# Cache copies cut into pieces of about 4 KB and all issued in the gate stage

### Which function is being tuned?

```python
def _out_proj(x, oa, ob, za, zb, ga, gb, w_br_a, w_br_b, w_out, ln_g, ln_b):
    ya = oa.reshape(n, l, A_WIDTH) * jax.nn.silu(za)
    yb = ob.reshape(n, l, B_WIDTH) * jax.nn.silu(zb)
    m = jax.nn.sigmoid(ga) * (ya @ w_br_a) + jax.nn.sigmoid(gb) * (yb @ w_br_b)
    h = (DN_ALPHA * x + m @ w_out).astype(jnp.float32)
    ...                                  # LayerNorm of h

def _sample_layer(x, cache_a, caches_b, ...):
    kv_a = jnp.concatenate([cache_a, jnp.stack([ka, va], axis=2)], axis=1)
    ...
    states = [kv_a[:, -ca:]]             # cache shifted by the 8 new rows
    for (win, dil), cache, q, k, v in zip(B_PAIRS, caches_b, qb, kb, vb):
        kv = jnp.concatenate([cache, jnp.stack([k, v], axis=2)], axis=1)
        ...
        states.append(kv[:, -cb:])       # 128, 512 and 2048 rows of 512 numbers
```

### What does the change do?

Each copy is described to the DMA as an array of 16 by 4, 2 or 16 contiguous pieces (4080 bytes for the 510-row copies, 4032 for the 504-row ones, 3840 for the small ones) in place of rows. Attention issues none; each gate item of chunks 1 to 14 issues three large ones, and one or two small ones, and none is left for later.

```diff
         def bg_copy(e, c):
             nm, s, r0, n = c
-            e.dma_start(out=sst[nm][s, r0 - 8:r0 - 8 + n, :], in_=cache[nm][s, r0:r0 + n, :]).then_inc(bg_done, 16)
+            d = sst[nm].shape[2]
+            parts = 16 * (n * d // 16 // 960 if n == 120 else 16)
+            o, i = (v.rearrange("n d -> (n d)").rearrange("(a b c) -> b a c", b=16, c=n * d // parts)
+                    for v in (sst[nm][s, r0 - 8:r0 - 8 + n, :], cache[nm][s, r0:r0 + n, :]))
+            e.dma_start(out=o, in_=i).then_inc(bg_done, 16)
...
         def act_attention(e):
...
-                if op in ("P", "Z", "Z2"):
-                    piece = st["i"]
-                    if a0 + 10 <= piece < a1 - 24:
-                        if piece % 4 == 0 and big:
-                            bg_copy(e, big.pop(0))
-                        if piece % 4 == 2 and small:
-                            bg_copy(e, small.pop(0))
...
-            return big + small
-
-        def act_output(e, big):
+
+        def act_output(e):
+            big, small = list(bg_big), list(bg_small)
             for it in items:
                 q, c, b = it["q"], it["c"], it["bank"]
-                for _ in range(0 if not 2 <= it["l"] < 16 else 2 if it["p"] == 0 else 1 + (it["l"] % 3 > 0)):
-                    if big:
-                        bg_copy(e, big.pop(0))
+                if 1 <= it["l"] < 15:
+                    for todo, n in ((big, 3), (small, 2 if it["l"] < 3 else 1)):
+                        for _ in range(n):
+                            if todo:
+                                bg_copy(e, todo.pop(0))
...
-            for c in big:
-                bg_copy(e, c)
+            assert not big and not small
```

More of the change, by code:

```diff
@@ L908, in act_attention @@
         def act_attention(e):
-            big, small = list(bg_big), list(bg_small)
-            a0, a1 = G["A"]["first_piece"], G["A"]["end_piece"]
-            piece = 0
             for st in steps:
@@ L1026, in act_program @@
             e.wait_ge(nb_set, 1)
-            big = act_attention(e)
-            act_output(e, big)
+            act_attention(e)
+            act_output(e)
         def dve_attention(e):
```

### What does the profiler show before the change?

How to read it: one execution, slowest core, us unless ns; L and a number is a source line. 1 busy time by engine, 2 the same in 40 slices (tenths; PEclk the granted TensorE clock), 3 DMA queues, 4 the chain that set the end, 5 groups by cost and what they waited for, 6 DMA issues and landing times.

```text
span 1918.5 us, 34412 instructions; the slowest of 8 cores (1881.4 to 1918.5 us)
## 1 busy us (share of the span) xinstructions
PE 1821.9 (95%) x11498; PEld 942.7 (49%) x11498; DVE 1035.1 (54%) x1683; ACT 611.7 (32%) x928; POOL 569.6 (30%) x1206
## 2 busy tenths in 40 slices
PE   5899989999999979999998899999999999999997
PEld 1344444456665645555554444544454444444443
DVE  1445445554666535556667754444444443349877
ACT  0343332223544435565556322222222222100000
POOL 3565546654444432222222112111221212100000
PEclk9999999999999989999999999999999999999999
DMA  9998768998798898875645555655666566998722
GB/s 158 146 158 145 134 128 151 171 167 185 157 177 159 154 160 187 172 168 159 168 120 169 135 140 157 160 157 140 177 149 160 155 149 141 208 279 266 263 77 88
DMA packets 83722, 311.56 MB, mean 162 GB/s; under 512 B 22496, under 2 KB 36320, under 8 KB 74464
## 3 DMA queue, kind: packets, MB, share of 16 engines
q0 software_dynamic: 34848, 123.92, 39.8%
q10 hardware_dynamic: 3584, 89.27, 17.1%
q1 hardware_dynamic: 45120, 96.18, 15.5%
HBM read 388.80 MB, written 133.69 MB: 272 GB/s over the span
## 4 chain that ended last, share of the span: by engine, by line
PE 74%; DMA 13%; DVE 4%; ACT 3%; issue 3%; another core or an unknown queue 1%; POOL 1%; ACTq 0%; DVEq 0%; SPq 0%; POOLq 0%
PE p_acc L653 25%; PE p_g L793 15%; PE p_o L868 11%; PE p_g L816 7%; PE p_acc L675 6%; DMA rawb<-wch 3%; DMA xT<-xt 2%; DMA yw<-wch 2%; PE p_g L831 2%; DMA cbk<-ck_b 2%; DMA w<-w_za 2%; PE p_st L716 2%; PE p_tr L702 1%; DMA biasQ<-bias_b 1%
## 5 line engine op out<-in xcount | busy, mean ns | idle before, releaser
L653 PE MATMUL p_acc<-w,xT 128*128 128x512 bf16 (+1 forms) x2800 | 632.8, 373 | 32.1 <-DMA w<-w_b2kv 16.2
L653 PEld LDWEIGHTS p_acc<-w,xT 128*128 128x128 bf16 x2800 | 261.1, 99 | 301.4 <-issue 70.5
L868 PE MATMUL p_o<-wo,mT 128*128 128x512 bf16 x1088 | 236.8, 381 | 2.6 <-DVE hs L1334 2.6
L957 ACT ACTIVATE PT<-p_st 128x1024 bf16<-128x1024 f32 x165 | 168.1, 1019 | 173.3 <-PE p_st L716 109.7
L1090 DVE TENSOR_TENSOR PT<-PT,maskt 128x1024 bf16<-128x1024 bf16 x165 | 119.1, 722 | 120.0 <-ACT PT L957 118.4
L675 PE MATMUL p_acc<-xT,w 128*128 128x256 bf16 x1536 | 183.4, 274 | 0.0
L793 PE MATMUL p_g<-xx,ct 128*128 128x512 bf16 x768 | 176.2, 379 | 1.3 <-DVE gb_t L1308 0.8
L1487 POOL TENSOR_TENSOR mo<-ga_t,gb_t 128x512 bf16<-128x512 f32 x64 | 83.0, 1303 | 315.9 <-DVE gb_t L1308 281.2
L868 PEld LDWEIGHTS p_o<-wo,mT 128*128 128x128 bf16 x1088 | 106.9, 98 | 132.4 <-issue 5.2
L675 PEld LDWEIGHTS p_acc<-xT,w 128*128 128x128 bf16 x1536 | 146.0, 98 | 27.2 <-issue 9.6
L793 PEld LDWEIGHTS p_g<-xx,ct 128*128 128x128 bf16 x768 | 74.7, 98 | 93.2 <-issue 4.3
(11 more groups left out here) (157 smaller groups left out, 2515.0 us busy)
## 6 DMA issues: line engine op xcount, KB each, us to landing
sst_b<-cache_b ACTq DMA_DIRECT2D x64, 1020.0 KB, 8.3
xT<-xt POOLq DMA_DIRECT2D x73, 512.0 KB, 10.8
hs<-xo SPq DMA_DIRECT2D x17, 1024.0 KB, 9.0
cbk<-ck_b POOLq DMA_DIRECT2D x16, 1024.0 KB, 11.1
y<-hs SPq DMA_DIRECT2D x16, 1024.0 KB, 8.7
sst_b<-cache_b ACTq DMA_DIRECT2D x16, 1008.0 KB, 8.7
xs<-xT SPq DMA_DIRECT2D x17, 512.0 KB, 9.0
xT<-xs SPq DMA_DIRECT2D x17, 512.0 KB, 7.9
```

The source lines that it names most:

```text
L653: mm = e.matmul(p_acc[st["bank"]][:, 0:st["w"]], lhsT=xT[n % 4][:, k, :], rhs=wslot[st["slot"]][:, k, 0:st["w"]], start=(k == 0), stop=(k ...
L868: mm = e.matmul(po[b][:], lhsT=mT[n % 2][:, k, tl * 128:(tl + 1) * 128], rhs=wo[cg][:, k, :], start=(k == 0), stop=(k == 15))
L957: e.activation(out=PT[st["u"] % 2][:], in_=p_st[:], func=AF.Exp, scale=SCALE).then_inc(exped, 1)
```

### What were the times without the change?

| what | value |
|---|---|
| time, median of 3 runs | 1929.0 us (1925.98 to 1935.94) |
| profiled execution, its own time | 1920.25 us |
| span of its slowest core (core 3) | 1918.5 us (cores: 1881.4 to 1918.5) |
| TensorE (PE) busy | 1821.9 us, 95% |
| VectorE (DVE) busy | 1035.1 us, 54% |
| DMA moved | 311.56 MB |
| ScalarE's queue (cache copies) | 3584 packets, 89.27 MB, 17.1% of 16 engines' span |
| median from issue to landing, large copy | 8.3 us |

### Faster or slower?

Slower: a run takes 10.1% more time than it did.

The changed kernel takes 2121.27 us (median of 4 runs, 2119.26 to 2122.36) against 1927.49 us: 1.1013 times the time before, 95% interval 1.0982 to 1.1043. The change costs some 194 us.

A forecast was written before the change was run, and what follows sets the result against it. TensorE was taken to bound all three stages. From 1929 us, 13 us of waits and after-effects (3 + 5 + 5) were subtracted and 2 us for busier stretches added: 1918 us, 8 times in 10 between 1905 and 1950.

The forecast's parts named there:

- TensorE bounds all stages, DMA shows as short waits: All three stages: TensorE is the limit; DMA adds only short waits, in the gate stage 6.4 us in four for yw.
- Tight, but it fits: Gate chunks 1 to 14: copies grow from 34.5% to near 60% of DMA engines, beside 26% for other queues; 2 us charged.
- Small pieces let the weights through sooner, so that they offset the added copies: Gate stage: 4 KB packets replace 25 KB ones, weights wait behind less, offsetting added copies; rawb's landing stays near 16.7 us.
- Attention's copies cost TensorE next to nothing: Attention: the copies there cost TensorE next to nothing, so no gain was counted for taking them out.
- Left-over copies drain while hs is loaded, and the wait goes with them, for 3 us: Behind the last item: left-over copies drain during the hs load; removing them saves about 3 us of waits.
- The wait at the head of the gate stage stays: Head of the gate stage: TensorE's wait for ga_t remains, so nothing is gained there.
- An after-effect of about 1.7 us a wait: Matmuls after an idle spell run slower, about 1.7 us a wait; three such after-effects go, counted as 5 us.
- The other side: Gate stage: three copies at once delay rawb or yw in 14 chunks, 63 us less 13, about 1979 us; slower: 0.26.
- The late waits for yw: Late gate stage: two waits for yw of some 2.6 us each go, counted as 5 us.

### Why was the prediction wrong?

The forecast was 1918 us, a gain of 11; measured were 2121.27 us, a loss of 194. The main cause is the amount of copying put into the gate stage: 6.7 MB a chunk in place of 3.8, in a stage whose loads of weights form a loop with next to no slack. With the new places alone and the old form of copy the kernel took 2096.29 us, 1.089 times before; with half of each large copy left out and all else as changed, 1911.53 us in one run. The small pieces add a smaller part of their own: alone, at the old places, they made it 1.0173 times before.

**TensorE bounds all stages, DMA shows as short waits.** Right of the kernel before. But a short wait was read as slack. Each chunk's weights come by three loads: rawa and rawb, which VectorE combines, and yw, which is issued behind that and which the sample product needs; only behind this product are the next rawa and rawb issued. This loop took 37.3 us a chunk, as much as TensorE's work. VectorE already stood 23.2 us waiting for rawb in nine of thirteen chunks, which was in the trace before and which the prediction did not weigh. From such a point a later landing is paid nearly in full: rawb and yw together land 16.8 us later (26.1 + 14.7 against 16.7 + 7.3), and the chunk is 17.6 us longer. With the new places alone it was 13.1 and 14.3 us, with the small pieces alone 4.6 and 4.0.

**"Tight, but it fits."** This is the step that failed: that the DMA engines could take six large copies a chunk beside the weights, rawb's landing staying near 16.7 us, for a charge of 2 us. In place of the 2 us the gate stage took 219 us more. The copies' share was put near 60% with 26% for the rest, and measured were 63.2% and 26% (21.2, 4.4 and the small rest), so the share was nearly right; but it was a share of a chunk of 37 us in the forecast and of 54.9 us in the run. The 48.8 us of engine time measured do not fit in 37 us. They are not fixed by the bytes alone: an estimate with the 3.7 us per MB of the half-copy kernel, and 10 us for the other queues, is 35 us. With the old pieces 36.6 us were measured, which would need engines busy 98% of a chunk of 37.3 us without a gap. And in the longer chunks that came of it, where these engines were 71% busy on average, rawb still took 22.7 us.

**Small pieces let the weights through sooner, so that they offset the added copies.** Wrong, and in sign. At the old places the small pieces alone made the kernel 1.0173 times as long, rawb landing after 17.6 us for 16.7 and yw after 11.0 for 7.3. At the new places they brought rawb from 22.7 to 26.1 us, and the kernel from 1.089 to 1.1013 times before. The 25 KB of the prediction were a mean over two kinds of packet. The 112 copies make 3584 packets, 32 each, and a large copy of 1.04 MB moves in 16 packets of 65,280 bytes (in a stretch of 10 us of the kernel with the new places alone this queue has 16 packets with 1.04 MB), so the other 16 carry next to nothing. The Trainium skill says in DMA: Bandwidth & Descriptors, under Queues, rings and completion order, that each DMA engine takes turns between the queues packet by packet, a packet there being a group of typically 9 to 17 descriptors. By that rule smaller pieces need not make a turn shorter. No run here shows how long a turn is; with 65,280, 16,320 and 4080 bytes a piece rawb landed after 22.7, 23.0 and 26.1 us.

**Attention's copies cost TensorE next to nothing.** Wrong for the cores that set the time. Without them, cores 0, 3 and 6 reach the gate stage at 1038.7, 1033.3 and 1037.9 us where it was 1054.8, 1054.7 and 1054.9. Their waits for weights and cache blocks between 600 and 1040 us fall from 15.6, 15.9 and 13.0 us to 2.8, 3.7 and 3.3. The cores that were early before gained nothing: core 5 goes from 1029.0 to 1037.2 us, for which no run gives the cause. The last of the eight arrives at 1039.1 us in place of 1054.9. These 16 us were the real prize of the change, and the loss in the gate stage buries them. They are most likely what the half-copy kernel shows as its 14 us.

**Left-over copies drain while hs is loaded, and the wait goes with them, for 3 us.** Wrong. Only one copy, of 120 KB, was issued that late, at 1662.75 us; the count of copies in the code should have been followed through. With no copy issued in the last chunk VectorE still waits for hs:

```profile
DVE hs L1329 <- DMA hs<-xo: 30.6, 3, 27.9
```

Before, its longest wait was 27.7 us. TensorE's wait behind it is 2.8 us where it was 2.56. Most likely hs waits beside the stage's other loads: GpSimd's queue, with two weight loads (wo) of 2 MB, held 82.5% of the engines from 1660 to 1700 us before, and 89.5% from 1860 to 1900 us after. No run tests it. The late waits for yw did shrink, from 6.0 us in three behind 1540 us to 2.6 us in one behind 1790 us.

**The wait at the head of the gate stage stays.** Wrong. It was 2.6 us and is 17.3. VectorE had stood 14.6 us there for an input of the gate products (xx), whose load was issued at 1056.4 us and landed after 28.2 us; the first copies were issued beside it, at 1061.6 us. This single wait is also in the half-copy kernel, with 13.9 us.

**An after-effect of about 1.7 us a wait.** Right: TensorE's busy time in the gate stage grew by 49.6 us over 27 waits, 1.8 us each, and the granted clock of 1100 to 1500 us fell from 1.00 to 0.87. The slower eight matmuls that the prediction named (1.01 us for 0.61) give only 0.4 us of it; the 24 behind them in the same product were slower too, in all 3.2 us for 1.8. Sixteen matmuls of 512 columns behind a wait took 5.20 us in place of 3.62.

**The other side**, three copies at once that delay rawb or yw in each of 14 chunks, was the right mechanism of lateness, at 4.5 us a chunk. It was 17.6, because both loads are late in every chunk and their delays add up around the loop. And "at once" is not enough for it: with three copies at once of half the bytes rawb landed after 15.0 us. Moving the full amount did not help either: with the same copies moved about 13 us later in the item, where they still met the loads, the kernel took 2114.25 us with the small pieces and 2169.37 us with the old ones.

What stays open is what the loads and copies contend for when the engines are not full. In bytes read and written (copies twice, casting loads twice, as they read 4 bytes for 2, stores once) the stretch of 1100 to 1500 us moves 297 GB/s before, 306 after and 331 with the new places alone: nearly 80% more copies in a chunk, and only 3 and 12% more bytes in a microsecond. That looks like a ceiling, but engines 71% busy do not show which. The Trainium skill gives in HBM Reference, under Specifications (TRN2), about 358 GB/s as a core's share of memory when both cores of a pair stream; an estimate from it, for the 17.1 MB of a chunk with the new places alone, is 48 us, against 51.6 measured. No run here separates the memory from the engines. An even spread of six single copies over a chunk was not tried, so whether the same amount costs less when it comes in smaller bunches stays open too.

### What carries over to other kernels?

Before background copies are moved into a stage, add up the DMA engines' time of one period of that stage and compare it with the period, not with the span: above it the copies cannot fit, and at 98% of it or more the loads were late in all five kernels of this kind here, whatever their pieces and places. With small pieces they were a little late at 72% already (26.8 of 37.3 us). Then look for the loop: where a load is issued behind work that waits for another load, its landing time can be on the path at once, even if TensorE's list shows only a few microseconds of waiting; the other engines' waits for that load tell. Copies that look free on one core may cost on the one that sets the time, so read several cores.

### What did the runs show of the hardware?

The time that the engines spend on the same bytes is not a constant of the piece size. Worked out from share and bytes of the copies' queue in the stretch of 1100 to 1500 us, one MB of copies took all 16 engines 3.4 us before and 3.5 us with the new places alone (65,280-byte pieces), but 4.9 us when the same pieces were issued later in the item. With 4080-byte pieces it was 3.7 us in the half-copy kernel, 4.6 us at the old places, 5.2 us in the changed kernel and 5.7 us when issued later.

How much a bunch of copies delays a load issued beside it went with the bunch's bytes. With three or four copies an item in old pieces, yw lands after 14.4 us in place of 7.3, and the large copies themselves after 11.4 us in place of 8.5. With half of each large copy left out, yw lands after 6.8 us and the copies after 8.1. In the kernel with the old pieces issued later TensorE once stood 22.2 us for yw.
